# A merged stage order found by a dynamic program, and a reordered first chunk, in a fused decoder layer

**Trace summary.** The page is one execution under the profiler, slowest core; times in us unless marked ns, Lnnn a source line. Parts: engine busy times, 40 slices in busy tenths (PEclk is TensorE's granted clock), DMA queues, the critical chain, the costliest instruction groups (busy, mean ns, idle before and its releaser), DMA issues.

```text
span 2791.1 us, 47464 instructions; the slowest of 8 cores (2778.0 to 2791.1 us)
## 1 busy us (share of the span) xinstructions
PE 2416.1 (87%) x17936; PEld 1270.9 (46%) x17936; DVE 1413.9 (51%) x3256; ACT 1418.2 (51%) x3020; POOL 307.7 (11%) x683
## 2 busy tenths in 40 slices
PE   3567798887999789988999889997899999998797
PEld 2244353434554445445554545544555455553343
DVE  5365554367536664465545645446443554433542
ACT  1153354426652576248852688426885279851311
POOL 3012101211001110010100101001010000101200
PEclk9788899999999899999999999999999999999899
DMA  9955699962447234642445334443234432235343
GB/s 174 242 121 135 148 213 191 212 206 83 129 121 235 86 84 140 186 145 73 123 137 178 118 92 116 140 164 112 80 93 131 142 129 69 77 114 186 115 129 121
DMA packets 185492, 382.92 MB, mean 137 GB/s; under 512 B 90672, under 2 KB 97712, under 8 KB 185264
## 3 DMA queue, kind: packets, MB, share of 16 engines
q1 hardware_dynamic: 157584, 286.99, 33.8%
q0 software_dynamic: 12560, 37.84, 8.8%
q10 hardware_dynamic: 15120, 55.06, 6.2%
HBM read 346.88 MB, written 48.76 MB: 142 GB/s over the span
## 4 chain that ended last, share of the span: by engine, by line
PE 64%; DVE 15%; DMA 8%; ACT 6%; issue 5%; POOL 1%; SPq 1%; ACTq 0%; DVEq 0%; POOLq 0%
PE psb L147 38%; PE pss L147 16%; PE pso L147 9%; ACT P L155 3%; DVE TH L127 2%; ACT junk L155 2%; DMA UT<-UA 2%; DMA keep_b<-WB 1%; DVE RT L119 1%; DVE UTBF L119 1%; SPq L103 1%; DVE H L119 1%; DMA keep_a<-WA 1%; DMA cw_s<-cw 1%; DVE OXA L123 1%
## 5 line engine op out<-in xcount | busy, mean ns | idle before, releaser
L155 ACT ACTIVATE P<-pss 128x512 bf16<-128x512 f32 (+1 forms) x1728 | 879.5, 530 | 356.8 <-PE pss L147 331.2
L147 PE MATMUL psb<-UTBF,WB 128*128 128x512 bf16 (+1 forms) x3392 | 886.7, 381 | 27.4 <-DVE UTBF L119 13.6
L147 PE MATMUL pss<-QS,KE 128*128 128x512 bf16 (+3 forms) x1152 | 422.6, 368 | 36.1 <-ACT P L155 30.5
L147 PEld LDWEIGHTS psb<-UTBF,WB 128*128 128x128 bf16 x3392 | 304.7, 99 | 292.3 <-DVE UTBF L119 16.1
L147 PEld LDWEIGHTS pso<-VV,P 128*128 128x128 bf16 x4224 | 273.7, 99 | 211.4 <-issue 8.0
L147 PE MATMUL psb<-WB,AT 128*128 128x512 bf16 x1408 | 346.9, 380 | 7.0 <-DVE UTBF L115 3.3
L147 PE MATMUL pso<-VV,P 128*128 128x65 bf16 x4224 | 316.7, 195 | 3.2 <-DVE part L119 3.1
L127 DVE SCALAR_TENSOR_TENSOR TH<-TH,psb 128x512 f32<-128x512 f32 x176 | 120.6, 685 | 291.8 <-ACT TH L155 291.7
L123 POOL TENSOR_SCALAR SUMS<-SUMS 128x1 f32<-128x1 f32 x194 | 63.2, 326 | 1561.8 <-ACT junk L155 1557.2
L147 PEld LDWEIGHTS psb<-WB,AT 128*128 128x128 bf16 x1408 | 131.0, 98 | 150.3 <-DVE UTBF L115 9.1
L155 ACT ACTIVATE TH<-psb 128x512 f32<-128x512 f32 x176 | 104.7, 595 | 185.4 <-PE psb L147 176.4
(11 more groups left out here) (214 smaller groups left out, 2935.8 us busy)
## 6 DMA issues: line engine op xcount, KB each, us to landing
WB<-keep_b SPq DMA_DIRECT2D x322, 512.0 KB, 3.7
WA<-keep_a ACTq DMA_DIRECT2D x105, 512.0 KB, 4.9
WB<-wb POOLq DMA_DIRECT2D x46, 512.0 KB, 10.1
keep_b<-WB SPq DMA_DIRECT2D x46, 512.0 KB, 11.0
H<-x SPq DMA_DIRECT2D x32, 512.0 KB, 6.5
out<-FO SPq DMA_DIRECT2D x32, 512.0 KB, 4.1
XT<-x SPq DMA_DIRECT2D x28, 512.0 KB, 4.4
gpost<-gpost SPq DMA_DIRECT2D x24, 512.0 KB, 5.7
```

The source lines that it names most:

```text
L147: return self.carry(self.eng.matmul(*a, **k))
L155: return self.carry(self.eng.activation(**k))
```

**Starting point.**

| before | us |
|---|---|
| median of 3 executions (lowest to highest) | 2792.45 (2790.79 to 2986.32) |
| the profiled execution | 2792.21 |
| its span, slowest of the cores (fastest) | 2791.1 (2778.0) |
| TensorE matmuls (PE) busy, share of span | 2416.1, 87% |
| VectorE (DVE) busy | 1413.9, 51% |
| ScalarE (ACT) busy | 1418.2, 51% |
| GpSimd (POOL) busy | 307.7, 11% |
| HBM read, written | 346.88 MB, 48.76 MB |

**Task.**

```python
h = x + rmsnorm(concat(rmsnorm(short_conv(u)), rmsnorm(nsa(u))) @ w_out)     # u = rmsnorm(x), one product with w_in
h = h + rmsnorm(cross_attention(rmsnorm(h), rmsnorm(mem)) @ w_o_x)           # 4 heads of 256
h = h + rmsnorm((silu(g) * up) @ w_down)                                     # g, up = rmsnorm(h) @ w_gate_up, 1024 -> 2 x 2816
# nsa, for each block of 128 queries, 8 heads of 64 in 2 key groups:
#   o = gate0 * attend(compressed keys) + gate1 * attend(16 chosen blocks of 64 keys) + gate2 * attend(last 512 keys)
```

**Change tried.**

`merged` is replaced. Attention and dense stages are cut into blocks; a table gives each stage its load on TensorE, ScalarE and VectorE; a dynamic program chooses how many dense blocks stand beside each attention block, so that the sum over the blocks of the largest scaled load is least, within limits on how early or late the dense stages of a chunk may be. Inside a block the two kinds are spread by weight. In the first chunk, the input tiles, constants, weight casts and fills are issued in another order; the tiles borrowed for its weights are others (XT, gpost, unused halves of VV and KE in place of the WB slots); the stores to keep_a of the first nine weights come after the last rotation; and some loads come no earlier than the first selected-branch score.

```diff
-LAG = [0.0, 0.12, 0.25, 0.36, 0.43, 0.41, 0.45, 0.37, 0.36]
+def loads(stage):
+
+    s, a = stage[0], stage[1:]
+    pe = act = dve = 0.0
+    if s == "score":
+        br, c, (h, j, lo, hi, first, end) = a
+        pe = MM_US * (hi - lo) / 4 + (MM_US if br == "cmp" else 0.06 if br == "win" or j >= 4 * c else 0.0)
+        act = 0.13 + 0.1 * (hi - lo)
+    elif s == "value":
+        br, c, (h, j, lo, hi, first, end) = a
+        chosen = br == "cmp" and c >= ALL
+        pe = (0.056 if chosen else 0.03) * (hi - lo)
+        dve = (1.75 if chosen else 1.15) if end else 0.0
+    elif s == "sq":
+        act = 0.75 if a[0] == "ya" else 1.15
+    elif s == "unit":
+        dve = 0.48 if a[0] == "ya" else 0.75
+    elif s == "turn" and a[0] != "ox" and not (a[0] == "a" and a[1] > 1):
+        pe = 0.23 if a[0] == "ya" else 0.45
+    elif s == "gain":
+        dve = 0.68 if a[0] == "ya" else 1.2
+    elif s == "proj":
+        pe, act, dve = 8 * MM_US, 1.45 if a[1] in ("kc", "vc") else 0.0, 0.2
+    elif s == "cproj":
+        pe, act, dve = 8 * MM_US, (0.6, 0.0, 0.6)[a[2]], (0.0, 3.1, 1.2)[a[2]]
+    elif s == "out":
+        pe, act = 2 * MM_US, 0.75 if a[4] == 3 else 0.0
+    elif s == "qx":
+        pe, act = 2 * MM_US, 0.55 if a[2] == 3 else 0.0
+    elif s == "gu":
+        pe, act, dve = 2 * MM_US, 0.55 if a[2:] == (0, 3) else 0.0, 0.69 if a[3] == 3 else 0.0
+    else:
+        pe, act, dve = dict(angles=(0.0, 0.0, 8.0), sines=(0.0, 3.8, 0.0), rope=(0.0, 0.0, 4.1), vg=(1.1, 0.7, 0.0), hid=(0.46, 0.3, 0.5),
+                            hb=(0.4, 0.3, 0.0), cv=(0.15, 0.3, 0.0), ck=(0.15, 0.0, 1.4), csum=(0.4, 0.0, 0.2), pick=(0.0, 0.0, 3.6),
+                            bias=(0.23, 1.0, 0.0), post=(0.0, 0.0, 2.85), xs=(2 * MM_US, 0.55, 0.0), xv=(0.22, 0.0, 0.65), down=(2 * MM_US, 0.0, 0.0),
+                            half=(0.0, 0.0, 2.8), fin=(0.0, 1.6, 0.0), finpost=(0.0, 0.0, 2.85)).get(s, (0.0, 0.0, 0.0))
+    return pe, act, dve
+
+
+def blocks(stages, size):
+
+    out, cur, at = [], [], 0.0
+    for w, stage in stages:
+        cur.append((w, stage))
+        at += max(w, loads(stage)[0])
+        if at >= size:
+            out.append(cur)
+            cur, at = [], 0.0
+    return out + [cur] if cur else out
+
+
+def side_by_side(a, b):
+
+    placed = []
+    for part, lst in ((0.0, a), (0.5, b)):
+        total = sum(w + 0.02 for w, _ in lst)
+        at = 0.0
+        for w, stage in lst:
+            placed.append(((at + part * (w + 0.02)) / total, len(placed), stage))
+            at += w + 0.02
+    return [stage for _, _, stage in sorted(placed)]
+
+
+LOAD = dict(pe=1.0, act=1 / 0.85, dve=1 / 0.85, attention=1.1, dense=1.1)
+SIZE_A, SIZE_D, EVEN = 4.0, 1.7, 0.02
 
 
 def merged(n):
 
-    placed = []
-
-    def place(stages, start, length):
-        total = sum(w for w, _ in stages)
-        at = 0.0
-        for w, stage in stages:
-            placed.append((start + length * at / total, len(placed), stage))
-            at += w
-
-    place(memory_stages(), 0.3, 0.6)
+    att, att_end, den, den_end, out_end, ya_at = [], [0], [], [0], [0], []
     for c in range(n):
-        place(attention_stages(c, n), c, 1.0)
-        place(dense_stages(c), c + 1 + LAG[c], 0.97 + LAG[c + 1] - LAG[c])
-    return [stage for _, _, stage in sorted(placed)]
+        part = blocks(attention_stages(c, n), SIZE_A)
+        ya_at.append(len(att) + min(i for i, blk in enumerate(part) if any(stage[:3] == ("sq", "ya", c) for _, stage in blk)))
+        att += part
+        att_end.append(len(att))
+        stages = dense_stages(c)
+        k = 1 + max(i for i, (_, stage) in enumerate(stages) if stage[:2] == ("out", 0))
+        den += blocks(stages[:k], SIZE_D)
+        out_end.append(len(den))
+        den += blocks(stages[k:], SIZE_D)
+        den_end.append(len(den))
+    scale = np.array([LOAD["pe"], LOAD["act"], LOAD["dve"], LOAD["attention"], LOAD["dense"]])
+    ca = np.array([np.sum([(*loads(stage), w, 0.0) for w, stage in blk], axis=0) for blk in att])
+    cd = np.array([np.sum([(*loads(stage), 0.0, w) for w, stage in blk], axis=0) for blk in den])
+    sums = np.vstack([np.zeros(5), np.cumsum(cd, axis=0)])
+    NA_, ND = len(att), len(den)
+    low, high = np.zeros(NA_ + 1, int), np.zeros(NA_ + 1, int)
+    for i in range(NA_ + 1):
+        c = max(k for k in range(n + 1) if att_end[k] <= i)
+        late = c < n and i < att_end[c] + 0.12 * (att_end[c + 1] - att_end[c])
+        high[i] = 0 if c == 0 else den_end[min(c, n - 1) - (1 if late else 0)]
+    for c in range(1, n):
+        low[ya_at[c]:] = out_end[c]
+    best = np.full((NA_ + 1, ND + 1), np.inf)
+    came = np.zeros((NA_ + 1, ND + 1), int)
+    best[0, 0] = 0.0
+    for i in range(NA_):
+        for d in np.nonzero(np.isfinite(best[i]))[0]:
+            to = np.arange(max(d, low[i + 1]), min(high[i + 1], d + 40) + 1)
+            if len(to) == 0:
+                continue
+            part = (ca[i] + sums[to] - sums[d]) * scale
+            cost = best[i, d] + part.max(axis=1) + EVEN * (part[:, 0] - ca[i][0]) ** 2 / max(0.5, ca[i][0])
+            better = cost < best[i + 1, to]
+            best[i + 1, to[better]] = cost[better]
+            came[i + 1, to[better]] = d
+    d = int(np.argmin(best[NA_] + ((sums[ND] - sums) * scale).max(axis=1)))
+    path = [d]
+    for i in range(NA_, 0, -1):
+        d = int(came[i, d])
+        path.append(d)
+    path.reverse()
+    order = []
+    for i in range(NA_):
+        order += side_by_side(att[i], [x for blk in den[path[i]:path[i + 1]] for x in blk])
+    order += [stage for blk in den[path[-1]:] for _, stage in blk]
+    first = sum(len(blk) for blk in att[:att_end[1]])
+    mem = [stage for _, stage in memory_stages()]
+    for i, stage in reversed(list(enumerate(mem))):
+        order.insert(int(0.3 * first) + int(0.6 * first * i / len(mem)), stage)
+    return order
...
-FIRST_A = ("WB0", "WB1", "WB2", "WB3", "WB4", "WA0", "WA1", "WA2", "WA3", "WX0", "WX1", "WX2", "MTC1", "XT0", "XT1")
+FIRST_A = ("XT0", "XT1", "WA0", "WA1", "WA2", "WA3", "MTC1", "GP0", "GP1", "WX0", "WX1", "WX2", "VV", "KE0", "KE1")
...
+    calm = order.index(("score", "slc", 0, tiles("slc", 0)[0]))
...
-            slot_next.setdefault(slot_end[before_in[use]], []).append(use)
+            slot_next.setdefault(max(slot_end[before_in[use]], calm if name == "A" else 0), []).append(use)
...
+        def pool_first(tt):
+            if tt == 1:
+                pool_load(slot_order["A"][1])
+                pool.dma_start(out=WG[:], in_=krows(wg_d)).then_inc(*ev.up("cast_wg", "cast_wg", by=16))
+            if tt == 2:
+                pool_load(slot_order["A"][2])
+                pool.dma_start(out=PES[:], in_=pe_d).then_inc(*ev.up("cast_pes", "cast_pes", by=16))
+            if tt == 3:
+                for use in slot_order["A"][3:9]:
+                    pool_load(use)
+                for dst, src in ((W2K[:], krows(w2k_d)), (W2V[:], krows(w2v_d)), (tri[:], tri_d), (cmpb[:], cmpb_d),
+                                 (VCMP[:].rearrange("p j g e -> p (j g e)"), vinit_d)):
+                    pool.dma_start(out=dst, in_=src).then_inc(*ev.up("cast_more", "cast_more", by=16))
+                for use in slot_order["A"][9:N_A]:
+                    pool_load(use)
+                for dst in (KE[0][64:128, 0:CH], KE[1][0:64, 0:CH]):
+                    pool.dma_start(out=dst, in_=ewide_d[:, 0:CH]).then_inc(*ev.up("cast_near", "cast_near", by=16))
+                for use in slot_order["B"][:NB]:
+                    pool_load(use)
+
         def gpsimd_program():
             pool.dma_start(out=shift[:], in_=shift_d).then_inc(*ev.up("cast_shift", "cast_shift", by=16))
-            for use in slot_order["A"][:6]:
-                pool_load(use)
-            pool.dma_start(out=PES[:], in_=pe_d).then_inc(*ev.up("cast_pes", "cast_pes", by=16))
+            pool_load(slot_order["A"][0])
             pool.memset(HALF[:], 0.5)
             pool.memset(POWER[:], -0.5).then_inc(*ev.up("pool_mean", "power"))
             pool.wait_ge(*ev.at("power"))
-            pool.dma_start(out=WG[:], in_=krows(wg_d)).then_inc(*ev.up("cast_wg", "cast_wg", by=16))
             for n, (stage, *a) in enumerate(order):
-                if stage == "unit" and a[:2] == ["a", 0]:
-                    for use in slot_order["A"][6 + 9 * a[2] // 4:6 + 9 * (a[2] + 1) // 4]:
-                        pool_load(use)
-                    if a[2] == 1:
-                        for dst, src in ((W2K[:], krows(w2k_d)), (W2V[:], krows(w2v_d)), (tri[:], tri_d), (cmpb[:], cmpb_d),
-                                         (VCMP[:].rearrange("p j g e -> p (j g e)"), vinit_d)):
-                            pool.dma_start(out=dst, in_=src).then_inc(*ev.up("cast_more", "cast_more", by=16))
-                    if a[2] == 3:
-                        for dst in (KE[0][64:128, 0:CH], KE[1][0:64, 0:CH]):
```

(36 more changed lines are left out.)

**Predicted.** The prediction took TensorE to set the pace for most of the run, with only its idle time to win. It summed 35 - 8 + 30 - 3 = 54 us, so 2738 us, range 2685 to 2792 us.

**Effect.** The edit saved 1.2% of the run time.

| | before | after |
|---|---|---|
| median of the executions, us | 2792.72 | 2762.12 |
| ratio, 95% interval | | 0.9884 (0.9853 to 0.9916) |
| span of the slowest core (fastest) | 2791.1 (2778.0) | 2761.7 (2740.7) |
| VectorE busy | 1413.9 | 1411.5 |
| ScalarE busy | 1418.2 | 1423.9 |

The kernel is 1.2% faster, 30.6 us by the medians. The same work is done and the same bytes are moved, so the time came out of idle time.

A forecast was written before the change was run, and what follows sets the result against it.

The forecast's parts named there:

- only idle time could be won: Whole run: TensorE is busy over four fifths of the long middle and no matmul is removed, so only idle time can go.
- 35 us in the first chunk, 27 after a deduction: First chunk's chain: 35 us saved on three transfers, less 8 us that may be lost again in the next stretch.
- 12 us of the first wait: Start of first chunk: about 12 of 22 us saved waiting for constants behind four input tiles and six casts.
- 5 us of the wait for the moved key tile: First chunk: about 5 us saved of the 12 us that the chain waits for the moved key tile.
- 18 us of the wait behind the store: First chunk: about 18 of 22 us saved where a store of cast weights stands ahead in the queue.
- 8 us lost to casts behind the denser second chunk: Stretch from 350 to 650 us, DMA 0.83 busy: 8 us of the first chunk's saving lost again.
- 30 us from ScalarE's exponentials: Merged order after the start: 30 of TensorE's 59 us waiting for exponentials hidden by more dense work alongside.
- 3 us lost to VectorE: Starts of dense phases: regrouping dense stages into blocks may worsen TensorE's waits on VectorE, 3 us lost.
- The way to the other side: Whole kernel: badly bunched dense work starves ScalarE, bares VectorE's chains, delays casts; some 30 us lost, 2822 us; slower chance 0.05.

**Why the forecast was right in direction and range, and where it was wrong.**

**The outcome and its main cause.** The kernel became 1.2% faster (ratio 0.9884, interval 0.9853 to 0.9916), 2762 us against a forecast of 2738 in a range from 2685 to 2792. It came out within 2%, to which the forecast gave a chance of 0.50, beside 0.45 for faster. The main cause is the new merged order: put alone into the kernel before, it gave 0.9917, some 23 us. It works by keeping VectorE-heavy dense phases away from VectorE-heavy attention phases: TensorE's waits for VectorE behind 300 us fell from 159 to 93 us, and with VectorE's load taken out of the program's cost they were 208 us and the kernel took 1.0263 of the time before. The order's gain hangs on the balance of ScalarE too (1.0015 with ScalarE's load taken out); how that comes about is not shown.

**That only idle time could be won: right.** Busy times and bytes hardly moved; TensorE's idle time fell from 374.8 to 344.8 us, and that is the gain.

**35 us in the first chunk, 27 after a deduction: the step that failed.** The rework of the first chunk alone was worth 5 us (0.9981, interval 0.9957 to 1.0005), and nearly the whole miss of 24 us between 2738 and 2762 lies here. The pieces were read off the chain of waits one by one and added:

- 12 us of the first wait. The projection did start 13.6 us sooner, at 24.0 us instead of 37.6. But ScalarE's first eviction behind it started at 41.5 us, as before (41.1), since the same change made its event count the last of the fills that had been moved behind the rotation angles. With that one event moved the eviction started at 27.8 us.
- 5 us of the wait for the moved key tile. It grew instead. The chain before passed through one of the quicker of four moves (12 us); the last of them took 29.0 us before and 41.3 after (medians of the cores), though it was issued at nearly the same time (44.6 and 45.0 us), and the last key landed at 86.7 us instead of 73.2. Small moves and large casts share the DMA, whose busy share was 1.03 in the first 70 us before and 0.97 after (packets are counted where they start, so a share can pass 1). The same move of 32 KB takes 3.6 us from issue to landing in the median of the run. When the last one was issued, 7 to 10 weight casts were in flight on a core before, and 12 to 14 after, since the change issues them in one burst up to 35 us; that this is why it grew was not tried. The Trainium skill, in "DMA: Bandwidth & Descriptors", section "Issuing engines are not separate DMA queues", says that DMAs started by the different engines run on the same 16 DMA engines and interleave. The trace agrees: moves issued by SyncE, with casts issued by GpSimd in flight, landed up to 41.1 us later on the slowest core.
- 18 us of the wait behind the store. The store is gone from the chain; of this and the rest, 12.7 us had arrived at the first compressed score (134.9 to 122.2 us).
- And then 7 of these 12.7 us were lost again before chunk 1, which began 5.8 us sooner. Some 3 of them belong to the new order and some 3 to the rework: alone, each stretched the way from the first score to chunk 1 by 2.7 or 2.8 us. In this stretch the chain now passes through an input tile (XT<-x, 11.87 us on core 3) on all eight cores, with the rework alone on six, with the order alone on three (7.4 us at most, at a later tile), and on none before. The casts that fill the far half of the key tiles were moved to this moment: issued at 157 us on core 3, 10 us ahead of the input tile. The same load took 3.5 to 4.5 us before and with the order alone, and 7.7 us and more with the rework. That the casts delayed it is argued from these traces, not tried by moving them.

The failing idea is the sum. Here each wait of the chain hid another just behind it, on another engine or in the same DMA, and what was saved at one link wasn't passed on whole: with the misplaced event moved to the first fills, 13.7 us at the eviction were 8.8 us at the first score and 5.0 us at chunk 1.

**8 us lost to casts behind the denser second chunk: not seen.** The forecast called the stretch from 350 to 650 us, with a DMA share of 0.83, the one with the busiest DMA; it was busier in the first 140 us (1.03 and 0.93), and the long waits for moves lie there. TensorE's idle time in chunk 1 was 47.5 us before and 46.0 after. The second chunk didn't become denser; the program put 111 us of dense matmuls there instead of 157, by its own table.

**30 us from ScalarE's exponentials, 3 us lost to VectorE: the net size nearly right, the mechanism wrong.** The forecast took the largest wait in the list, for exponentials, and had the new order hide half of it. That wait rose, on core 3 from 57.7 to 84.6 us. What fell was the set of many smaller waits for VectorE, 159 us together, which the forecast put down as a loss of 3. The net was 23 us instead of 27. That these two are close is luck: neither of the two terms came true. A row at the top of a list of waits isn't the sum that matters: six rows for VectorE that each fell, rotations from 24.2 to 5.0 us and partial results from 25.2 to 4.2 on core 3 above all, outweighed it. That ScalarE's load has to be in the cost all the same shows in the run without it, 1.0015 of the time before.

**The way to the other side: real, but not taken.** The forecast's slower case was dense work bunched beside the wrong attention blocks, VectorE's chains laid bare, 2822 us. The part on VectorE came with VectorE's load left out (1.0263, with 208 us of waits for VectorE) and with the program's amounts spread evenly inside the chunks (1.0134, with 176 us; 44 us of that run's loss are three stalls, each behind a late row of positions). VectorE's load in the program's cost is what kept the change away from it.

**What to carry to other kernels.**

When two streams of work share one in-order list on every engine, balance them by each engine's load in each short stretch, and sum the waits by engine before deciding which engine matters: here, moving amounts of dense work between chunks without that placing gained nothing. When instructions are moved across a point where an event takes a semaphore's running count, look at what that event now waits for; the sign is a wait that ends with an instruction whose output the waiting one doesn't read. And don't add up the links of a start-up chain: follow a saving to the next fixed point (here the first score and the next chunk); with the DMA full, the links behind it took 8.7 of the 13.7 us here. And where a chain passes through one of several transfers of the same tile, look at all of them.

**What the runs showed of the hardware.**

With the DMA busy for nearly all of the first 70 us (share 0.97), the time from issue to landing of a 32 KB move went from 3.6 us (median of the run) to as much as 41.1 us. Holding back five of the casts in flight, 1 MB read each, did not shorten the wait for the moves of rotated keys: the last of them took 30.4 us with the five and 29.5 without (medians of the eight cores). In the kernel before, where it was issued some 20 us later, it took 10.1 us.
